# Turning a paged cache's keys by transposing transfers instead of PE transposes and DVE copies

**Profile.** One profiled execution on the slowest core, in us unless ns is written; L12 is line 12 of the kernel. 1 busy time (PEld: TensorE's weight loads), 2 busy tenths in 40 slices (PEclk: granted clock), 3 DMA queues, 4 the chain that ended last, 5 costly groups with the idle time before them and its releaser, 6 DMA issues.

```text
span 2935.2 us, 68022 instructions; the slowest of 8 cores (2877.1 to 2935.2 us)
## 1 busy us (share of the span) xinstructions
PE 2384.1 (81%) x26547; PEld 1639.0 (56%) x26547; DVE 1972.8 (67%) x4457; ACT 1960.4 (67%) x3760; POOL 998.1 (34%) x882
## 2 busy tenths in 40 slices
PE   0556688888889889989888988886767999999984
...
GB/s 157 104 77 110 134 50 45 65 92 72 89 108 106 103 100 92 109 105 90 114 113 84 97 94 126 134 183 148 148 160 109 102 153 145 144 151 160 177 83 122
DMA packets 245455, 334.19 MB, mean 114 GB/s; under 512 B 34612, under 2 KB 194796, under 8 KB 244959
## 3 DMA queue, kind: packets, MB, share of 16 engines
...
## 4 chain that ended last, share of the span: by engine, by line
PE 42%; ACT 18%; DVE 15%; DMA 10%; issue 9%; POOL 3%; SPq 2%; another core or an unknown queue 1%; DVEq 0%; ACTq 0%; POOLq 0%
PE pt L156 18%; PE z L156 13%; PE po L156 12%; ACT AR L156 9%; DVE early L156 3%; DVE AR L156 2%; SPq L156 2%; ACT early L156 2%; DVE C L156 2%; DVE sc L156 2%; ACT Fc L156 1%; DMA pti<-ptab 1%; DMA xr<-x1d 1%; DMA rec<-krec 1%; POOL E L156 1%
## 5 line engine op out<-in xcount | busy, mean ns | idle before, releaser
L156 ACT ACTIVATE AR<-z 128x1024 bf16<-128x1024 f32 (+2 forms) x606 | 577.7, 963 | 137.3 <-PE z L156 122.5
L156 PE MATMUL z<-AR,cbf 128*128 128x512 bf16 (+1 forms) x1120 | 315.2, 402 | 25.6 <-ACT AR L156 19.9
L156 ACT ACTIVATE AR<-AR 128x1024 bf16<-128x1024 bf16 (+3 forms) x299 | 305.9, 1023 | 20.8 <-DVE AR L156 17.9
L156 DVE TENSOR_TENSOR AR<-AR 128x1024 bf16<-128x1024 bf16 x256 | 203.8, 796 | 114.3 <-ACT AR L156 88.0
L156 POOL TENSOR_TENSOR E<-E,C 128x512 f32<-128x512 f32 (+1 forms) x99 | 123.1, 1243 | 221.8 <-ACT E L156 221.8
L156 DVE SCALAR_TENSOR_TENSOR early<-pt,wdc,early 128x256 f32<-128x256 f32 (+1 forms) x378 | 172.1, 460 | 29.3 <-ACT early L156 23.0
L156 DVE SCALAR_TENSOR_TENSOR C<-z,wfc,C 128x256 f32<-128x256 f32 x348 | 163.2, 480 | 40.7 <-ACT C L156 35.0
L156 PE MATMUL z<-QTa,AR 128*128 128x256 bf16 (+1 forms) x1152 | 177.2, 280 | 5.6 <-DMA AR<-krec 3.3
L156 PE MATMUL pt<-winb,early 128*128 128x512 bf16 (+1 forms) x784 | 171.5, 363 | 9.9 <-DVE rec L156 1.9
L156 POOL DMA_INDIRECT wide<-cache_k,s_idx x64 | 66.8, 1044 | 324.5 <-PE pt L156 255.2
L156 PEld LDWEIGHTS z<-AR,cbf 128*128 128x128 bf16 x1120 | 99.5, 103 | 116.9 <-ACT AR L156 31.7
...
## 6 DMA issues: line engine op xcount, KB each, us to landing
AR<-krec SPq DMA_DIRECT2D x288, 192.0 KB
...
xt<-xp SPq DMA_DIRECT2D x47, 512.0 KB, 4.1
...
wide<-w_ada POOLq DMA_DIRECT2D x16, 512.0 KB, 10.4
x1d<-xt SPq DMA_DIRECT2D x16, 512.0 KB, 3.4
...
```

The source lines that it names most:

```text
L156: ins = make(*a, **kw)
```

**Starting point.**

| | us |
|---|---|
| median of 3 runs (lowest, highest) | 2938.44 (2928.08, 3045.15) |
| span of the profiled execution, slowest core | 2935.2 |
| its spans over the 8 cores | 2877.1 to 2935.2 |
| PE busy | 2384.1 (81%) |
| DVE busy | 1972.8 (67%) |
| ACT busy | 1960.4 (67%) |
| GpSimd busy | 998.1 (34%) |
| chain that ended last, by engine | PE 42%, ACT 18%, DVE 15%, DMA 10%, issue 9% |

**Reference program.**

```python
past_k = cache_k[l][page_table].reshape(bs, past_len, SB_HEADS, SB_HEAD_DIM)
past_v = cache_v[l][page_table].reshape(bs, past_len, SB_HEADS, SB_HEAD_DIM)
...
z = jnp.einsum('bqhd,bkhd->bhqk', q.astype(f32), k.astype(f32)) * (SB_HEAD_DIM ** -0.5)
z = z + bias.astype(f32)[None, :, None, None]
mask = k_pos[None, :] < q_pos[:, None]
log_beta = jax.nn.log_sigmoid(z)
log_one_minus = jnp.where(mask, jax.nn.log_sigmoid(-z), 0.0)
later = lax.cumsum(log_one_minus, axis=3, reverse=True) - log_one_minus
att = jnp.where(mask, jnp.exp(log_beta + later), 0.0)
out = jnp.einsum('bhqk,bkhd->bqhd', att, v.astype(f32))
```

**Modification.** A new stream `t` on SP turns a whole unit's keys in one transposing transfer from `skp` to `skt`. It waits for the gather and for the score matmuls of the unit before. The PE transposes, the DVE copies and their two PSUM bank uses per unit go; the score matmuls wait for the transfer, and so does the next gather into `skp`. The strings of `ORDER` of all five engines are replaced as a whole, for all streams.

```diff
+    def dma_start_transpose(self, *a, **kw):
+        return self.go(self.e.dma_start_transpose, a, kw, False)
...
+    skt_dma = Ticks(sem("skt_dma"), [(n,) for n in range(NS)], 16)
...
-    samp_dve = Ticks(sem("samp_dve"), [(k, n) for n in range(NS) for k in ["kt0", "kt1", "a2", "a1", "a0"] + (["R"] if SUNITS[n][1] else []) + ["o"]] + [("red",), ("f",)])
+    samp_dve = Ticks(sem("samp_dve"), [(k, n) for n in range(NS) for k in ["a2", "a1", "a0"] + (["R"] if SUNITS[n][1] else []) + ["o"]] + [("red",), ("f",)])
...
-        "e": [x for n in range(NS) for x in [(("ek", n, 0), 1, samp_dve.at("kt0", n)), (("ek", n, 1), 1, samp_dve.at("kt1", n)), (("ez", n), 3, samp_dve.at("o", n))]] + [(("eo",), 1, samp_dve.at("f"))],
+        "e": [(("ez", n), 3, samp_dve.at("o", n)) for n in range(NS)] + [(("eo",), 1, samp_dve.at("f"))],
...
+        def samp_turn():
+            for n in range(NS):
+                if n:
+                    sp.wait_ge(*bank("ez", n - 1).ready(1))
+                sp.wait_ge(*skp_dma.at(n))
+                sp.dma_start_transpose(out=skt, in_=skp).then_inc(*skt_dma.tick(n))
+                yield
...
         def sample():
             for n, (s, G) in enumerate(SUNITS):
-                for hf in range(2):
-                    g = bank("ek", n, hf)
-                    pe.wait_ge(*g.vacant())
-                    pe.wait_ge(*skp_dma.at(n))
-                    turn(g, skp[:, hf * 1024:(hf + 1) * 1024]).then_inc(g.full, 1)
-                    yield
                 g = bank("ez", n)
                 pe.wait_ge(*g.vacant())
-                pe.wait_ge(*samp_dve.at("kt1", n))
+                pe.wait_ge(*skt_dma.at(n))
...
-                for hf in range(2):
-                    if n and hf == 0:
-                        dve.wait_ge(*bank("ez", n - 1).ready(1))
-                    dve.wait_ge(*bank("ek", n, hf).ready())
-                    dve.tensor_copy(out=skt[:, hf * 8:(hf + 1) * 8, :], in_=v8(bank("ek", n, hf).bf)).then_inc(*samp_dve.tick("kt%d" % hf, n))
-                    yield
...
                 if n:
-                    pool.wait_ge(*bank("ek", n - 1, 1).ready())
+                    pool.wait_ge(*skt_dma.at(n - 1))
```

More of the change, by code:

```diff
@@ L907, in describe @@
              out_act, out_dve, out_pool, mdn_dma, halo_act, halox_act, halof_act, halom_dve, halo_dve, halo_pool,
-             hmx_dma, skp_dma, samp_act, samp_dve, samp_pool, smx_dma, fr_act, fr_dve, fr_pool, dcs_dma, mod_dve, mgv_dma, mst_dma]
+             hmx_dma, skp_dma, skt_dma, samp_act, samp_dve, samp_pool, smx_dma, fr_act, fr_dve, fr_pool, dcs_dma, mod_dve, mgv_dma, mst_dma]
     DONE += s8l_dma + s8s_dma + svp_dma + sR_dma + fr_dma + wm_dma + mbd_dma + halo_dma
@@ L1156, in mod_store @@
             yield
-        return {"i": start(), "x": blocks_in(), "p": keys_out(), "d": state_io(), "o": delta_out(), "k": keys_in(), "b": att_out(), "h": halo_io(), "e": samp_io(), "f": front_io(), "M": mod_io(), "y": rows()}
+        return {"i": start(), "x": blocks_in(), "p": keys_out(), "d": state_io(), "o": delta_out(), "k": keys_in(), "b": att_out(), "h": halo_io(), "e": samp_io(), "t": samp_turn(), "f": front_io(), "M": mod_io(), "y": rows()}
     def mixer_pe(pe):
@@ L3200 @@
-            "0A6U1U0U4U6ED0D1EDEDE6E4EA5EU5U3U2U5U3U7U5U2U3DU7EU5U3U2U7U3U5DEU2U7U3U5U2U7U3U5DEU2U7U3U5U2U7U3U5DEU2U7U3U5U2U7U3U5DEU2U7U3U5U2U7U3U5DEU2U7U3U5U2U7U3U5DEU2U7U3"
-            "G5G7G3G5G2G7DEG3G0G1G5G2U6U6U7U6U7U3U6U0U7U3U1U6U0D7DDE5EEDDDEG0G6G1G0G4G2G6G3G1DDDEG0EDDG4EEEEE"
+            "f0f1f0f2f1f2f0M1M1g1f1n2p2M0g1M2f0g1g0f1f1gg2n1c1gM2g0c2g0M1m0m2c0m2m1c2m1d0c1d2dM2dc0d2d2M2d1d1c2c1d0d2ddM2n0c1d2d0d2d0M2c0c1c0n1p0d1M2d0ddc0c1d0d2d0d2M0p2c2c1"
+            "M2p1p1c0M1c0c2p0M2e0p1ep1c1M1g2eg2p0c2c1g0e2p1p0ep1en0c2d0p1c2d1g2de2g1dp1ep0ep1m2m0d2m0m2d1m2d0m1n2g0d1m2g0m1m2e1c0em2em2p1c2m1p0g1m2c0m2p1d2g0ge1d2eem2c1m2m2d"
@@ new lines @@
+            "2g1gd1p2g0p1d2p0e2p1eg0ec0c2g1g1c0c1g2p2p0aae2m0m1bep1em0m2g0m2gm2abm1m2bm2p1e2abbm1ebabeg1gm1m2bp1p0p2m0c1am0bn0g2e1m0ac2bbm0eep0c2g1m0abm1m0d2bc0m1m2d1m2bp0bp"
+            "2p0e2bm1m1ed0g1eg0m2n1m2m1c0g1m2m1m2c1g2e0gm1ec1ep0p0d1m0m0c1p0m1d1e0g1gd1ed2eg2p0d2g2p0m2m1p0m2m1c2p1e0m2g2em1ec2g0m1m1c0m1m2g1m0c2m1m0e1m0p2p0eg2m0em0p2g0m1c0"
+            "d1g2d1d2g0g2e0m2c2em1ep1m0p2p1m2p0c2m1c1n0m2g0m2m1gg2m1e1gm2m0em2m0ep2g0m1p2m0g1an0d2am1c0p2e1bm0abm0ebm0d2em0am2c1m2g0bd2g0bp2abm0m2bc0e2m1abbp1m0ep1c0ep1m2g0a"
@@ new lines @@
+            "m2m0bbm0g2m0p1e0gd1abm1ebm1ep1p0bp0m1bd1abag1gd1c0g2bc2e0abg1c1em2bep2p1m2n0m1c2m0m1ap0e2m1bbm1em1m0em1m0d2m1m0ap2m0d1bbm0m1p2ac0p1bbe1p2m0abd0bec0eg2d1g2ac0bbc"
+            "2g0bbn0e2bp0p1g0eegc2p1c2g1ge1c2c0g2eg2ed0m2p1m2m0d1m2m0p2m1p2m0g1g2e1m0p2em0ec0m1m2g1m0c2m1c0m1g2m1e1m2c0p2eem2aag1d2c0bd2g1d1g1bg1abe1abbem0eabm1m0bm1g0am1gbm"
+            "2c1m2bm2e2abbm1ec1aebbm2am2g1gm1c2m1bn0bm1g0p1m2m0abbg2e0d1p2m1bam1bm1d2m1em2m1g2ad2g1bbp2m1em2n1m0p2bm1bp0p2g0m1baam0m1g2m1p0m1gbd0m1abm0p1bp1p0m1abd1bg1gd0g1b"
@@ new lines @@
+            "abe2g1am1bebp1ep0m2n1am2m1bbm2p1m0m2am0m2bc0m2bm2m1c2m0d1ac0m1bp2d1m0bm0c2p0p1abbp1m2e0d2d2an1bebc2p1ep1p0c2c1abbc0p2e1p0bbp2p0c2beec0c2c1g0g0c2g1p0c0ag1ac2bgab"
+            "c0bd2g2gad2e0bg1bc2g1abbm1m1am1bbm1ag1m2g1bbm2m1m2am1m2bc1c2ebem1abm1bm1g2c1m0g2am0bbm2g0e1m2d2c0d2abbd0abg0bg0ag0bbm2c0am2ebm2bg2c0agbbem0m1g1m0gm0m1ac2m0m1bm0"
+            "bm0m2n1g0m2bp1m2m0bg0d2p1m2m0be2m0aad1m0bm1m0g1ed0g1ap0bm1bm1n0eam1p2m0p1bbp0m1g2am1m2bbm2g1m2p0d2gam0bbm0p2p0p2m0abbd0ag0gd2g0bbe1g0abm0bp0p2m0ean0bbm0em2m0p1m"
@@ new lines @@
+            "2m0am2m0bm2m0bm0m2d1am2p1d2m0bbm0p2p1p0m1e2ad1bbd1ean0bbp0p1p0abbec1p2c0abc1bp0bc2e0bp1p2bec1ee2c0p1aac1c0beabc1bec0g2g2abbg2abbabc1bg0abc1be1abbc2abbabgbabg2gb"
+            "c2abbeg0c2d0abg0bec2abc1bm0m2d2m0c2m0abbm0g0abbg0m1m2abbm1m0c2m0m1ag0m2m1be2m1bg1m0ec1aem0bbg2m0c1m2d0g0d0d2abg2bbg2abm1m2m1bg2am0gc1n0bm0m0m1m0c1abm0bm0abc1bg0"
+            "gm0ae1m0g2bbm2p0m2em0ag2n0bep2d1m0bm1m0am1d0bbm0m1g2d0p1g2c0m1abm2bm1m2p0p1p2c1m0abbg0m1c2m0m1abc1g0m2bgp2d1abm2bm1p2p1p2m1abe1bd2eg2gd2eabg1c0c1bc0g2abbm2m1m2m"
@@ new lines @@
+            "1m0c2m1m0am1m0bm1p2p0m1n2m0m1p2m1e0bm1aem1bd2m1ebp0c1ad2bbc2p0c1bp0bp0d1ac2ad1bn2bg0c2c1p0abp0p2c0e1bbg0ebc2g0ebg0p1d2p1p2p1gg2gd2g1c0c1p2c2aae0bc1g2abbm2c1eabb"
+            "m2m2abm2bg1am1g2bbm1m2m1ac2m1bbc1eam2bbg2m1m0ac1m0n2bbm0g2m0m2ag0e1bbm0m2d0m2m2d0ad2bm2ebm2g2am2bebn1d2g1ac2bbm1am1m2g0bbm0m2c1m0m2ac0m2g1bm2bm2c0m2gad2bd2g0gbg"
+            "0c2d1g0ae1bc0bbg2ag2p0bm2em0ag2c0ebp2m1bm0m1am0m1c2g1m0bbgm0p2m0bam0p2bm0m2g0gg2p0bap0m2p1m2bn2m0g1c2m0ap1d0bbe0p1bap1c2bed2bbg1ead1bg0ac1m2m2c0m2m2g1m2m1bn0m2m"
@@ new lines @@
+            "1bg0p1m2ap1m2gbc2m1abm1bp1c2abbm2g1gm2c1d0m2abm2bc0m2g1ad2bg1bd2p1d0e1m0m0p0eabm0ep2bd2p0m1m2abg1m2g1bm2am2m1bc0m2m1bg2m0c1m2p0am2bbc0p1g2abbm0m2c1p2am0bg1d0be1"
+            "d0g2d2ag2bebeg2p1m0m2ap0m1m2bbp0c2g0p1m2gam2bbc2m1abbm1m2c1m2abm2bg1gm1c2m1n0am1g0bbp1p0m1m2g1d0p2m0m1am0d1bm0bm1m0g2d0g1p2m0m1an2e1m0p2bbm0p2abp2m0ebg0em1bm0bg"
+            "2m0p1m0gad1m0abm0p1p0p1m0bd0g0gd0bg1bn2g1abp2m1ap2m0m1m0m1p1e0babm2m2m1m2em1m2em1m2d0p1m0d2p1m0m0p2p1n0m2bd2e0d2c1aebbep1p2p1p0ae2bbc1eabbep1c2ac0c1bbe2ac0bbeea"
@@ new lines @@
+            "c2bbh1abbh0jjc2je1ajbbc0c2eabeh1bjjh1ajc0bbjc2g1g0ae1bbh0g2jc2jh0ajebjg0bc2geabh1c2bjjh1abjbjc2g1gg1abbh2d0g1h0jjje2jd1m0m1am0m1bbm1g0em1c0h1eajbbh2jg0m1ajbbjm0"
+            "m1c2m1m0am1h0bbg1h2jabbc1jjm0jac0m2bbm2g1m2g1m2h0ah1d2bbjd2jjd0jg0g1m0m1g0c1e0abbm2m1ec2eah1g0bbjgm2jm2c1m2abm2bm2m1c2m1abbh1g2gm2jabd2bjm0g2h1m0g2m0jm2je0p1m2m"
+            "1d2g2eg2aebbh0d1g1bjm2bjm1am0m2h1bg0jm2jagm1bm1m2h1m2ajp2jbbm1am1bg2gm2d1bh0m2g1ajm2g1bbjm2p0p1m0h2ag1d0jbg1bd0jd2ag2bbm1m2e1ah0m2bbm2jeg2jem0gm1m0ah1bbm0jm0jm0"
@@ new lines @@
+            "m1ag0gm0m1bg0bh1m0g2am0m2jbbjm2m0h1m2m0jm2m0jm2ad1m0m2bbe2m1m0am1d0em1bd0eh1bm2jad2jbbh1m2ajd2bm0bjm2e0j1m2ad2bd2d1ebd1ed1e0abbd2abbabbbbababA2K1bbK1bA2A0aababI"
+            "2bH2K1aH2H1bbbbabaK1A2bH1U2U1U0abU2U1U0bU2U1A0abU2U1A0U2U1A0U2U1U0bU2U1U0abU2U1bU0U2aU1bbA0U2U1U0U2U1A0abbU2A1A0U2U1U0U2baU1U0U2bU1U0U2abbU1A0U2U0aU1U2D0bbU1U2a"
+            "bU1U2bD1DDU2abbDU2DDabU2DbDDU2abDbA2DabbE1E0U2EEabA2EEU2EbA2EU2EaEU2EbbEaU2U0U1bbU2U0abU1U2U0bA1U2U0abbU2U1U0U2U1A0aU2bbU1A0U2aU0bbU1A2U0U1U2aU0U1bbU2U0abU1bU2U"
@@ new lines @@
+            "0aU1bbA2U0U2D1U0U2abbU0D2DbDbU0aDbDU0DbaU0DDbDU0baDbE0DabE1EbA2EbU2aEbEU2EabEA2EU2EEU2bbEA2U1U0U2baU1U0U2aU1U0U2bU1U0abU2A1bU0U2U1baU0U2U1A0bU2U1A0U2A0U1U0U2bU1"
+            "U0bU2U1abaU0U2U1bU0A2D1baD0U2DbDU2bDbaDU2bDDbU2aDbDU2aDbU2DbabU0U2E1baA0bE2EU0EbabEU0EEbbA0EU0EEU0aEbaA0EU0bU2U1U0abbU2U1abU0U2bU1U0U2abbA1U0abU2U1U0bU2U1A0abU2"
+            "A0U1U0A2U1U0U2bU1U0abbU2U1abU0U2bU1U0baA2U1D2U0bU1aU0bU1bD0DDU1abbDU1DDabU1DbDDU1abDbE1DabbE0A2EEaU2bbEEU2EabbA2EU2EEU2baEbA2EU2U1U0U2babU1U0U3U2U4U1U0A3U2bbU3U"
@@ new lines @@
+            "4U1U0U2A5U6U3U4D1bA5A0U2U6D0DU3DU7U2U6U3U4U5U7U2U6E3DDA4DE5EEU4U6U2U7U4EU2U6U7A4EU6A7U4U2A7U4U2U7U4U2EU6U7DDEU2U6U7DU2A6EU4U6U2U7U4DEU2A7DU4A2U0U4A2U0U4U2U0U4U1"
```

(75 more changed lines are left out.)

78 lines of the change are left out of this document (removed).

**Forecast.** TensorE (PE) was taken to bound the kernel where the change acts. 2938 us less 60 us of PE work and 10 us from the new order gave 2868, rounded to 2870 us; 8 times in 10 within 2800 to 2990 us.

**After the run.** New time over old: 1.0042, so close to no change.

The changed kernel takes 2957.48 us against 2946.46 us of the kernel before, measured on the same chips (medians of 20 runs each): ratio 1.0042, 95% interval 1.0022 to 1.0062. That is about 12 us more.

A forecast was written before the change was run, and what follows sets the result against it.

The forecast's parts named there:

- PE bounds the middle stages, and 60 of the 79 us of PE reach the end: From 1000 to 1800 us PE is busy 89%; of 79 us of PE work removed, 60 us come off the end.
- the new sequence gives 10 us more: Loading and turning may start earlier, in the stage where PE is 60% busy; the new order gives perhaps 10 us.
- a transposing transfer costs no engine time, only DMA time, 4 to 8 us to its landing: 64 transfers of 512 KB within SBUF, each allowed up to twice a plain transfer's 3.4 to 4.1 us.
- The way in which it would end slower: Transfers take some 20 us of SP or its queue, holding attention up 3 us each: about 3060 us.
- the likeliest case: Whole kernel: faster by over 2%, chance 0.50.

**Why the prediction was wrong.**

Forecast were 2870 us, about 70 us less; the time came out 12 us above the kernel before. The main cause: the removed work was worth nearly what was forecast, but the new sequence that came with it and the waits that the transfers brought to SP's queue took more than all of it back, and the largest single part of that, 32 us, is one late gather. In microseconds from the measured ratios: -56 for the work taken away (the turning left out in the old sequence, 0.9809), +31 for the new sequence (0.9915 with the same work), +37 for the transfers (1.0042 with them): +12. Averaged over the eight cores, not taken from the slowest, the three are -32, +21 and +38 us, which adds up to +27. The signs are the same either way; the sizes are rough.

**That PE bounds the middle stages, and 60 of the 79 us of PE reach the end.** Near the mark at the slowest core. With the turning left out of the kernel before and nothing in its place, the kernel took 56 us less by the ratio, 48 us by the mean times.

**That the new sequence gives 10 us more.** Wrong, and one of the two steps that failed. It costs 22 to 31 us. The forecast had PE 60% busy before 520 us and took that for room to fill; the sample's units do start 250 us earlier, but PE's busy time before 520 us hardly grows (318 us, before 314 us). What was seen instead are two things. The new sequence puts the last unit's gather behind the FFN's weight loads, and PE waits 22.6 us for it even in the changed kernel with the turning left out and no transfer in between; with that gather left out the cost of the sequence falls by about 14 us (ratio 0.9867). In the old sequence the weight loads go out more than 200 us ahead of the last gather, and without the turning PE's waits there have none for a gather of keys. And PE takes 23 us more for the same instructions, at a mean granted clock of 0.917 instead of 0.935: 0.83 instead of 0.89 from 200 to 520 us, the stage that was to be filled, and 0.94 instead of 0.97 from 520 to 1800 us. Why the clock is lower there was not isolated.

**That a transposing transfer costs no engine time, only DMA time, 4 to 8 us to its landing.** The landing was right, 5.2 us in the median, but the word "only" is the second step that failed: the sum put what a transfer does to the queue that issues it at nothing. Issuing one holds SP for 2.8 us in the median, 10 us at the crowded end, against 0.47 us for a plain copy. In time that part is small: plain copies in the same places won about 10 us. The larger part is the wait ahead of the transfer, for which the sum had no term: SP takes its steps in order, and while it waits for the gather no key load goes out. All transfers with their waits cost 37 us. The Trainium skill, in VectorE: DVE Perf Modes, section The three transpose paths, gives 1309 ns for one 128x128 block by DMA; for 16 blocks that would be an estimate of 21 us, and the trace, with a median of 5.2 us, does not agree. The Trainium skill, in Advanced Engine Details and Errata, section X-Bar Transpose (TRN2), says that "TRN2 transpose DMAs are as fast as regular DMAs"; for the landing the traces come near to it (5.2 us against 4.5 us for plain copies in the same places), for the issue they do not.

**The way in which it would end slower.** It was named in part: the key loads of the attention queued behind the transfers on SP. But it was hung on how long a transfer takes, and priced as 3 us for each of 64. From 520 to 1900 us PE waited only 4.4 us for keys in the changed kernel. The largest loss is at one transfer, the last, and it is its gather that takes long: it landed 57 us after its issue, behind fifteen weight loads, and PE then stood 38.3 us for a key load (32.7 to 40.5 us on the eight cores). Without the last unit's gathers the kernel was 32 us faster (0.9933), and with the weight loads moved behind them 27 us faster (0.9951). Some 14 of the 32 us are those that the new sequence loses even without transfers. What remains of the loss, about 10 us of the transfers and 17 us of the sequence, was not traced to a wait.

**What the range missed.** It reached 2990 us and so held the time itself, but the likeliest case had the wrong sign; that the time fell inside is no merit of the sum. A change that replaces the order of all steps is two changes, and the second was priced at 10 us without a row behind it.
